# A ring of fourteen 1 MB slots, with at most four transfers in flight, in a weight-streaming kernel on eight cores

## The chip, the cores and the metric

The kernel runs on the 8 cores of one Trainium2 chip. The time is the device time of the slowest core, in microseconds. Every core works on its own part of the tokens and reads its own copy of all the weights; the cores exchange nothing.

## The reference

One layer of a decoder trunk is computed (DEPTH = 1), in float32: a sequence of 512 tokens with 2048 features, a Conformer convolution module, and a squared-ReLU MLP of width 8192, both pre-normed and modulated by vectors computed from `c`:

```python
cs = jax.nn.silu(c)
mod = cs @ ada_w[i] + ada_b[i]
sh1, sc1, g1, sh2, sc2, g2 = [m[:, None, :] for m in jnp.split(mod, 6, axis=-1)]
h = rms_norm(x, norm1_g[i]) * (1 + sc1) + sh1
...
u = h @ w_in + b_in
a, gt = jnp.split(u, 2, axis=-1)
u = a * jax.nn.sigmoid(gt)
... # causal depthwise convolution of width 31, + b_dw
u = jax.nn.silu(layer_norm(u, ln_g, ln_b))
return u @ w_out + b_out
...
x = x + g1 * y
h = rms_norm(x, norm2_g[i]) * (1 + sc2) + sh2
x = x + g2 * sq_relu_mlp(h, mlp_w1[i], mlp_w2[i])
return rms_norm(x, final_g)
```

The matrices are `ada_w` (2048 x 12288), `conv_w_in` (2048 x 4096), `conv_w_out` (2048 x 2048), `mlp_w1` and `mlp_w2` (2048 x 8192 each way): 285 MB together in float32, all of which every core reads once.

## The kernel before

Each core has 64 tokens, with 30 more ahead of them for the convolution. The host lays all weights out as one array, `stream[NU][128][4096]`: 136 units of 2 MB, in the order in which they are used. A unit is 128 partitions by 4096 floats, so each partition's row is 16 KB. `UNITS` names them: "ada" units hold two chunks of 128 outputs of the modulation, "in" and "out" units belong to the two matrices of the convolution module, "up" and "down" units to those of the MLP. The order is: 16 ada units; then for each of 8 blocks two in units and one ada; then ada and out units mixed; then up and down; and at the end 8 ada units for the gate `g2`.

The units go through a ring of `SLOTS` = 7 slots of 2 MB, `raw`. SP (SyncE) issues all transfers in stream order, from one queue. Before unit n it waits in `wait_used` until unit n - 7 has been used (L219, L197 to L203): the semaphore is `ada_used` for what DVE reads, `f32_used` for what PE reads directly, and `wlo_done` for what DVE and ACT split. Nothing else holds SP back. Each slot has one semaphore, `raw_in`, which rises by 16 with a transfer; the users wait for a multiple of 16 of it (`wait_unit`, L192).

The last four units (`TAIL_UNITS`) come in parts with a semaphore each, `tail_in`: seven halves of 1 MB, then 512, 256 and 256 KB (L224).

Who uses a unit:
- ada: DVE multiplies each half elementwise with `cs` and sums over the row (`product`, L572), one instruction of 128 x 2048 for each half.
- in and out: PE takes them as the moving operand in float32, eight matmuls of 512 columns to a unit, behind one wait for the unit.
- up and down: ACT rounds each half ("piece", `PIECE` = 2048) to `whi` (L406), DVE subtracts to get `wlo` (L681), and PE multiplies with both.

At the end of the stream DVE alternates between a product of the last ada units and the gated sum of a chunk (`gate_chunk`, L722); after the last part come the last gated sum, a square and a column sum, a root (L553), a reciprocal (L764), the scaling (L766) and three stores from SP (L227).

Of the kernel before, what the change touches and what calls it, by code (L numbers as in the profile page):

```python
# [20 lines left out]
F32 = mybir.dt.float32  # L21
# [4 lines left out]
P = 128  # L26
CORES = 8
D = 2048
# [11 lines left out]
ADA_PER_UNIT = UNIT // D  # L40
SLOTS = 7
PIECE = UNIT // 2
WS = 3
IN_BLOCKS = KC // 2
# [30 lines left out]

TAIL_UNITS = 4
TAIL = [(u, lo, D) for u in range(NU - TAIL_UNITS, NU) for lo in (0, D)][:-1]
TAIL += [(NU - 1, D, D // 2), (NU - 1, D + D // 2, D // 4), (NU - 1, D + 3 * D // 4, D // 4)]
LAST_PARTS = len(TAIL) - (ADA_PER_UNIT * TAIL_UNITS - 1)


PIECES = [(u, lo) for u in range(NU) if UNITS[u][0] in ("up", "down") for lo in (0, PIECE)]
UP_LAST = {UNITS[u][1]: p for p, (u, _) in enumerate(PIECES) if UNITS[u][0] == "up"}

# [10 lines left out]
def trunk_kernel(nc, x, c, par, stream, out):  # L95
    with ExitStack() as ctx:
# [6 lines left out]

        raw = sb("raw", [P, SLOTS, UNIT])
        with ExitStack() as early:
# [55 lines left out]
        raw_in = [sem(f"raw_in{i}") for i in range(SLOTS)]  # L161
        tail_in = [sem(f"tail_in{i}") for i in range(len(TAIL))]
        ones_set, ident_clear, ident_set, fold_set = sem("ones_set"), sem("ident_clear"), sem("ident_set"), sem("fold_set")
# [31 lines left out]
        def wait_used(eng, unit):  # L195

            kind = UNITS[unit][0]  # L197
            if kind == "ada":
                eng.wait_ge(ada_used, ADA_PER_UNIT * (index_of(("ada",), unit) + 1))
            elif kind in ("in", "out"):  # L200
                eng.wait_ge(f32_used, index_of(("in", "out"), unit) + 1)
            else:
                eng.wait_ge(wlo_done, max(p for p, q in enumerate(PIECES) if q[0] == unit) + 1)  # L203

# [7 lines left out]
        @block.sync  # L212
        def _(sp):
            sp.dma_start(crow[:], c.rearrange("(a n) -> a n", a=1)).then_inc(c_in, 16)
            sp.dma_start(xh[:], x).then_inc(x_in, 16)
            sp.dma_start(pr[:], par).then_inc(par_in, 16)
            for unit in range(NU):
                if unit >= SLOTS:
                    wait_used(sp, unit - SLOTS)  # L219
                if unit < NU - TAIL_UNITS:  # L220
                    sp.dma_start(slot(unit), stream[unit]).then_inc(raw_in[unit % SLOTS], 16)  # L221
                for i, (of, lo, n) in enumerate(TAIL):
                    if of == unit:
                        sp.dma_start(slot(unit)[:, lo:lo + n], stream[unit][:, lo:lo + n]).then_inc(tail_in[i], 16)  # L224
            for i, (a, b) in enumerate(STORES):
                sp.wait_ge(out_ready, i + 1)
                sp.dma_start(out[:, a * T:b * T].rearrange("p (k t) -> p k t", t=T), normed[:, a:b, :]).then_inc(out_done, 16)  # L227
            sp.wait_ge(out_done, 16 * len(STORES))

        @block.tensor  # L230
        def _(pe):
# [40 lines left out]
            for b in range(IN_BLOCKS):  # L272
                if b >= 2:
                    pe.wait_ge(rows_ready, b - 1)
                for k in range(KC):
                    unit = unit_at["in", b, k // 8]
                    if k % 8 == 0:
                        wait_unit(pe, unit)
                    if b == 0:
                        pe.wait_ge(h_ready, k + 1)  # L280
                    last = mm(ps[0:TH, IN_BANK[b % 2], :], h[:, k, :], slot(unit)[:, k % 8 * N:(k % 8 + 1) * N],
                              k == 0, k == KC - 1)
                    if k % 8 == 7:
# [23 lines left out]
            for q in range(ROW_UNITS):  # L307
                wait_unit(pe, unit_at["out", q])
                for kk in range(2):
                    k = 2 * q + kk  # L310
                    pe.wait_ge(z_ready, k + 1)
                    for n in range(NB):
                        lo = (kk * NB + n) * N
                        last = mm(ps[0:T, n, :], z[:, k, :], slot(unit_at["out", q])[:, lo:lo + N], k == 0)
                last.then_inc(f32_used, 1)
            pe.wait_ge(z_ready, KC)
            for n in range(NB):
                unit = unit_at["out", ROW_UNITS + n]
                wait_unit(pe, unit)
                for kk in range(8):  # L320
                    k = 2 * ROW_UNITS + kk
                    last = mm(ps[0:T, n, :], z[:, k, :], slot(unit)[:, kk * N:(kk + 1) * N], False, k == KC - 1)
# [4 lines left out]
                last.then_inc(f32_used, 1)  # L327
            turn_y(NB - 1)
# [4 lines left out]
            def products(p):  # L333

                unit, lo = PIECES[p]
                kind, j, half = UNITS[unit]
                for o in range(0, PIECE, N):
                    i = (lo + o) // N
# [21 lines left out]
            def high(p):  # L360
# [6 lines left out]
                for bank, stationary, o, first in products(p):  # L367
                    if kind == "up" and j == 0:
                        pe.wait_ge(h2_lo, (8 * half + (PIECES[p][1] + o) // N) + 1)
                    mm(ps[:, bank, :], stationary, whi[:, p % WS, o:o + N], first)  # L370

# [19 lines left out]
        def _(act):  # L391
# [9 lines left out]
            def split_hi(p):  # L401
                unit, lo = PIECES[p]
# [3 lines left out]
                act.activation(whi[:, p % WS, :], slot(unit)[:, lo:lo + PIECE], ACT.Copy).then_inc(whi_done, 1)  # L406

# [28 lines left out]
            def copy_rows(b):  # L436
                act.wait_ge(f32_used, 2 * b + 2)
# [38 lines left out]
            for n in range(NB):  # L476
                act.wait_ge(f32_used, 2 * IN_BLOCKS + ROW_UNITS + n + 1)
                if n >= 2:
# [77 lines left out]
        def _(dve):  # L556
# [121 lines left out]
            def split_lo(p):  # L678
                unit, lo = PIECES[p]
                dve.wait_ge(whi_done, p + 1)  # L680
                dve.tensor_tensor(wlo[:, p % WS, :], slot(unit)[:, lo:lo + PIECE], whi[:, p % WS, :].bitcast(F32),  # L681
                                  ALU.subtract).then_inc(wlo_done, 1)
# [47 lines left out]
            last = KC - 1  # L730
            first_tail = KC - ADA_PER_UNIT * TAIL_UNITS
            for k in range(last):
                if k < first_tail:
                    unit, lo = ada_units[ada_next[0] + k // ADA_PER_UNIT], k % ADA_PER_UNIT * D
                    wait_unit(dve, unit)
                else:
                    unit, lo, _ = TAIL[k - first_tail]
                    dve.wait_ge(tail_in[k - first_tail], 16)
                product(G2 + k, slot(unit)[:, lo:lo + D])
                if k > 0:  # L740
# [10 lines left out]

            for i in range(LAST_PARTS):
                t = len(TAIL) - LAST_PARTS + i
                unit, lo, n = TAIL[t]
                dve.wait_ge(tail_in[t], 16)
                product(G2 + last + i, slot(unit)[:, lo:lo + n], n, lo - D)
                if i == 0:
# [80 lines left out]
```

## Time and profile before

| | |
|---|---|
| median of 3 runs | 862.79 us (860.22 to 864.67) |
| span of the profiled execution, slowest core (core 2) | 860.6 us |
| spans of the eight cores | 852.1 to 860.6 us |
| PE, DVE, ACT busy | 540.7 (63%), 642.6 (75%), 325.6 (38%) us |
| read from HBM by a core | 286.38 MB |
| mean rate over the span | 334 GB/s |
| transfers of the stream | 132 of 2 MB, 7 of 1 MB, 3 smaller |
| DMA packets | 21197 |

The span is from the first to the last instruction of a core, in one execution taken with the profiler. Times in the views below count from its start. The page gives the busy time of each engine; "DMA" is the mean busy share of the core's 16 DMA engines, and GB/s is what they moved. The windows give, for a stretch of time, its length, then for each of PE, PEld (weight load), DVE, ACT and POOL the busy time and number of instructions, then the granted TensorE clock, the DMA share and the GB/s. "SPq" is SP's instruction queue; its issue of a transfer is not the transfer, and "landing" is when the transfer's semaphore is complete. The chain that ended last is followed back from the last instruction, at each step to what released it.

### The profile page before, as it was taken

To read this page: it belongs to the slowest core of one execution; us is meant where nothing else is said; L and a number is where in the kernel's file an instruction comes from. 1 tells how busy PE (TensorE), PEld (TensorE's weight loads), DVE (VectorE), ACT (ScalarE), POOL (GpSimd) and SP (SyncE) were. 2 spreads that over 40 slices of the span, in tenths; PEclk is the share of its full clock that TensorE was granted. 3 is DMA by queue.
4 is the path that set the end of the run, shared out by engine and by line. 5 is a ranking of instruction groups with operands and counts; after the bars stand their busy time and mean duration, and the time that the engine had idled before them with its cause. 6 is when DMAs were issued, how large, how long until landed. Compare 5 with 4: busy or idle time off the path is not lost.

```text
span 860.6 us, 5427 instructions; the slowest of 8 cores (852.1 to 860.6 us)
## 1 busy us (share of the span) xinstructions
PE 540.7 (63%) x1800; PEld 304.2 (35%) x1800; DVE 642.6 (75%) x974; ACT 325.6 (38%) x367; POOL 0.7 (0%) x6
## 2 busy tenths in 40 slices
PE   6000059878983444558778888777777777777722
PEld 4000023333431111113456555454444555544511
DVE  0976726899889995445388888786777777777888
ACT  3211100000001400000367776666666575767522
POOL 0000000000000000000000000000000000000000
PEclk9999999999997687679799999999999989999955
DMA  8999999999999999999999999999999999999992
GB/s 265 334 340 341 342 336 339 342 343 339 341 342 342 343 340 342 347 337 349 345 342 345 337 345 343 339 345 342 345 342 341 338 340 341 343 344 340 344 343 100
DMA packets 21197, 287.25 MB, mean 334 GB/s; under 512 B 2353, under 2 KB 2737, under 8 KB 3377
## 3 DMA queue, kind: packets, MB, share of 16 engines
q1 hardware_dynamic: 21170, 286.92, 97.7%
q8 instruction: 14, 0.23, 0.1%
q14 instruction: 13, 0.11, 0.0%
HBM read 286.38 MB, written 0.52 MB: 333 GB/s over the span
## 4 chain that ended last, share of the span: by engine, by line
DMA 59%; DVE 24%; PE 8%; ACT 5%; issue 4%; SPq 1%; DVEq 0%; ACTq 0%
DMA raw<-stream 59%; DVE wlo L681 9%; PE ps L233 8%; DVE raw L572 7%; DVE conv L619 5%; ACT whi L406 4%; SPq L221 0%; ACT relu L515 0%; DVE x L722 0%; DVE h L695 0%; DVE conv L616 0%; DVE u L603 0%; DVE normed L689 0%; DVE centred L646 0%; DVE centred L641 0%
## 5 line engine op out<-in xcount | busy, mean ns | idle before, releaser
L681 DVE TENSOR_TENSOR wlo<-raw,whi 128x2048 fp32r<-128x2048 f32 x128 | 288.1, 2287 | 80.4 <-ACT whi L406 80.0
L406 ACT ACTIVATE whi<-raw 128x2048 fp32r<-128x2048 f32 x128 | 239.4, 1906 | 97.1 <-DMA raw<-stream 93.9
L572 DVE SCALAR_TENSOR_TENSOR raw<-raw,cs 128x2048 f32<-128x2048 f32 (+1 forms) x98 | 216.1, 2243 | 65.2 <-DMA raw<-stream 65.0
L233 PE MATMUL ps<-raw,h 128*94 128x512 f32 x256 | 123.3, 635 | 114.2 <-DMA raw<-stream 114.2
L233 PEld LDWEIGHTS ps<-raw,h 128*94 128x94 f32 x256 | 42.8, 173 | 184.0 <-issue 176.8
L233 PE MATMUL ps<-raw,z 128*64 128x512 f32 x128 | 71.0, 711 | 56.0 <-DMA raw<-stream 49.5
L233 PE MATMUL ps<-wlo,hid 128*128 128x512 f32 x256 | 77.6, 426 | 37.3 <-DVE wlo L681 35.7
L233 PE MATMUL ps<-wlo,h 128*128 128x512 f32 x256 | 78.4, 429 | 26.7 <-DVE wlo L681 24.3
L619 DVE SCALAR_TENSOR_TENSOR conv<-u,pr,conv 128x64 f32<-128x64 f32 x480 | 94.7, 274 | 0.0
L233 PE MATMUL ps<-whi,h 128*128 128x512 f32 x256 | 74.0, 412 | 15.1 <-ACT whi L406 8.8
L233 PE MATMUL ps<-whi,hid 128*128 128x512 f32 x256 | 74.0, 412 | 10.8 <-ACT whi L406 10.3
L233 PEld LDWEIGHTS ps<-wlo,hid 128*128 128x128 f32 x256 | 44.8, 193 | 68.8 <-DVE wlo L681 62.0
L233 PEld LDWEIGHTS ps<-wlo,h 128*128 128x128 f32 x256 | 45.2, 194 | 58.4 <-DVE wlo L681 51.3
L233 PEld LDWEIGHTS ps<-whi,h 128*128 128x128 f32 x256 | 48.4, 196 | 32.5 <-ACT whi L406 13.8
L233 PEld LDWEIGHTS ps<-whi,hid 128*128 128x128 f32 x256 | 46.6, 193 | 27.6 <-ACT whi L406 9.5
L233 PEld LDWEIGHTS ps<-raw,z 128*64 128x64 f32 x128 | 19.6, 163 | 102.6 <-issue 56.4
L480 ACT ACTIVATE rows<-ps 64x512 f32<-64x512 f32 x4 | 2.4, 590 | 116.6 <-PE ps L233 116.6
L440 ACT ACTIVATE rows<-ps 94x512 f32<-94x512 f32 x8 | 4.7, 592 | 87.1 <-PE ps L233 87.1
L427 ACT ACTIVATE modb<-mod,b1p,pr 128x1 f32<-128x1 f32 x16 | 6.2, 387 | 76.1 <-DVE raw L572 76.1
L233 PE MATMUL ps<-relu,ones 128*128 128x64 f32 x32 | 10.7, 437 | 28.0 <-ACT relu L536 28.0
L233 PE MATMUL ps<-conv,ones 128*128 128x94 f32 (+1 forms) x64 | 12.7, 363 | 21.8 <-ACT conv L453 18.3
L447 ACT ACTIVATE gate<-ps,pr 128x94 f32<-128x94 f32 x16 | 4.5, 335 | 53.9 <-PE ps L233 53.9
(74 smaller groups left out, 241.0 us busy)
## 6 DMA issues: line engine op xcount, KB each, us to landing
raw<-stream SPq DMA_DIRECT2D x132, 2048.0 KB, 36.0
raw<-stream SPq DMA_DIRECT2D x7, 1024.0 KB, 33.3
xh<-x SPq DMA_DIRECT2D x1, 752.0 KB, 6.0
raw<-stream SPq DMA_DIRECT2D x1, 512.0 KB, 33.6
raw<-stream SPq DMA_DIRECT2D x2, 256.0 KB, 27.0
out<-normed SPq DMA_DIRECT2D x2, 192.0 KB, 1.9
pr<-par SPq DMA_DIRECT2D x1, 383.0 KB, 7.5
out<-normed SPq DMA_DIRECT2D x1, 128.0 KB, 1.7
```

The source lines that it names most:

```text
L233: return pe.matmul(to, stationary, moving, start=first, stop=last, skip_group_check=True)
L406: act.activation(whi[:, p % WS, :], slot(unit)[:, lo:lo + PIECE], ACT.Copy).then_inc(whi_done, 1)
L427: act.activation(modb[:, SC1 + k:SC1 + k + 1], mod[:, SC1 + k:SC1 + k + 1], ACT.Identity, scale=col("norm1_g", k), bias=b1p[:, k:k + 1]).t ...
L440: act.activation(rows[0:TH, b % 2, :], ps[0:TH, IN_BANK[b % 2], :], ACT.Copy).then_inc(rows_ready, 1)
L447: ins = act.activation(gate[:, b % 2, i, :], turned(TURN_BANK[b % 2], 4, TH)[:, 2 + i, :], ACT.Sigmoid, bias=col("b_in", KC + 2 * b + i))
L480: act.activation(rows[0:T, n % 2, :], ps[0:T, n, :], ACT.Copy).then_inc(y_rows, 1)
L572: dve.scalar_tensor_tensor(source, source, 1.0, cs[:, at:at + n], ALU.mult, ALU.mult, accum_out=mod[:, column:column + 1]).then_inc(ada_us ...
L619: ins = dve.scalar_tensor_tensor(acc, src, tap, acc, ALU.mult, ALU.add)
L681: dve.tensor_tensor(wlo[:, p % WS, :], slot(unit)[:, lo:lo + PIECE], whi[:, p % WS, :].bitcast(F32), ALU.subtract).then_inc(wlo_done, 1)
```

## The change

The ring becomes fourteen slots of 1 MB. `slot`, `wait_part` (in place of `wait_unit`) and `wait_used` take a unit and a half, and every user waits for and releases a half. The source is the same array; a half is 8 KB of each 16 KB row. SP issues 271 halves and then the last half in three parts (512, 256, 256 KB), and for half `part` it waits for two things: that half part - 14 has been used, and that half part - 4 has landed. So at most `IN_FLIGHT` = 4 transfers are under way at once. The three last parts follow one another without a wait. The seven halves of the old tail are now ordinary halves of the ring. The computation and its order on PE, ACT and DVE are the same; `f32_used` counts halves.

```diff
-SLOTS = 7
 PIECE = UNIT // 2
+SLOTS = 14
+IN_FLIGHT = 4
...
-        raw = sb("raw", [P, SLOTS, UNIT])
+        raw = sb("raw", [P, SLOTS, PIECE])
...
-        def slot(unit):
-            return raw[:, unit % SLOTS, :]
-
-        def wait_unit(eng, unit):
-            eng.wait_ge(raw_in[unit % SLOTS], 16 * (unit // SLOTS + 1))
+        def slot(unit, half):
+            return raw[:, (2 * unit + half) % SLOTS, :]
+
+        def wait_part(eng, unit, half):
+            part = 2 * unit + half
+            eng.wait_ge(raw_in[part % SLOTS], 16 * (part // SLOTS + 1))
...
-            for unit in range(NU):
-                if unit >= SLOTS:
-                    wait_used(sp, unit - SLOTS)
-                if unit < NU - TAIL_UNITS:
-                    sp.dma_start(slot(unit), stream[unit]).then_inc(raw_in[unit % SLOTS], 16)
-                for i, (of, lo, n) in enumerate(TAIL):
-                    if of == unit:
-                        sp.dma_start(slot(unit)[:, lo:lo + n], stream[unit][:, lo:lo + n]).then_inc(tail_in[i], 16)
+            for part in range(NPART):
+                unit, half = part // 2, part % 2
+                if part >= SLOTS:
+                    wait_used(sp, (part - SLOTS) // 2, (part - SLOTS) % 2)
+                if part >= IN_FLIGHT:
+                    wait_part(sp, (part - IN_FLIGHT) // 2, (part - IN_FLIGHT) % 2)
+                if part < NPART - 1:
+                    sp.dma_start(slot(unit, half), stream[unit][:, half * PIECE:(half + 1) * PIECE]
+                                 ).then_inc(raw_in[part % SLOTS], 16)
+            for i, (lo, n) in enumerate(LAST_SPLIT):
+                sp.dma_start(slot(NU - 1, 1)[:, lo:lo + n], stream[NU - 1][:, PIECE + lo:PIECE + lo + n]
+                             ).then_inc(last_in[i], 16)
...
-                    unit = unit_at["in", b, k // 8]
-                    if k % 8 == 0:
-                        wait_unit(pe, unit)
+                    unit, half = unit_at["in", b, k // 8], k % 8 // 4
+                    if k % 4 == 0:
+                        wait_part(pe, unit, half)
...
             def split_hi(p):
-                unit, lo = PIECES[p]
-                wait_unit(act, unit)
+                unit, half = PIECES[p]
+                wait_part(act, unit, half)
...
-                    wait_unit(dve, unit)
                     for i, a in enumerate(UNITS[unit][1]):
-                        product(a, slot(unit)[:, i * D:(i + 1) * D])
+                        wait_part(dve, unit, i)
+                        product(a, slot(unit, i))
```

## Rows read from the trace of the kernel before

**Rows 1.** The page: DMA share and GB/s of the span in 40 equal slices.

```profile
DMA  8999999999999999999999999999999999999992
GB/s 265 334 340 341 342 336 339 342 343 339 341 342 342 343 340 342 347 337 349 345 342 345 337 345 343 339 345 342 345 342 341 338 340 341 343 344 340 344 343 100
```

**Rows 2.** The page: the chain that ended last, shares of the span by engine.

```profile
DMA 59%; DVE 24%; PE 8%; ACT 5%; issue 4%; SPq 1%; DVEq 0%; ACTq 0%
```

**Rows 3.** SP's waits (us, times, longest); L221's issues (ns min/median/max) and landings.

```profile
SPq L221 <- DVE wlo L681: 353.5, 61, 12.5
...
L221 SPq DMA_DIRECT2D raw<-stream x132: 327/328/1184, 2.0 to 793.0; - x132
...
DMA to landing us min/median/max: 14.1/36.0/48.1
```

**Rows 4.** Spans and mean TensorE clock of cores 2 and 4.

```profile
core 2: 860.6 us, clock 0.910
...
core 4: 857.1 us, clock 0.901
```

**Rows 5.** Windows of all cores: core 0 (three stretches) and core 7 (one).

```profile
60.00:800.00 740.00, 504.84 (x1676) 282.81 (x1676) 561.67 (x878) 293.19 (x283) 0.00 (x0) 0.92 1.00 343
800.00:812.00 12.00, 9.81 (x55) 7.32 (x54) 9.63 (x9) 6.31 (x10) 0.00 (x0) 1.00 1.00 347
820.00:835.00 15.00, 4.13 (x12) 3.00 (x12) 14.27 (x19) 4.15 (x18) 0.00 (x0) 0.50 1.00 346
...
820.00:835.00 15.00, 4.14 (x12) 3.01 (x12) 13.89 (x19) 4.15 (x18) 0.00 (x0) 0.50 1.00 343
```

**Rows 6.** The same view: core 4, then core 5, 820 to 835.

```profile
820.00:835.00 15.00, 3.94 (x12) 2.81 (x12) 13.14 (x16) 3.46 (x15) 0.00 (x0) 0.50 0.99 330
...
820.00:835.00 15.00, 4.13 (x12) 3.00 (x12) 13.37 (x19) 4.15 (x18) 0.00 (x0) 0.50 1.00 334
```

**Rows 7.** Line 224, the tail: issues (ns; first and last start) and landings.

```profile
L224 SPq DMA_DIRECT2D raw<-stream x10: 327/486/5135, 799.6 to 826.5; - x10
...
DMA to landing us min/median/max: 24.9/33.1/35.8
```

**Rows 8.** The same view: core 2, the end of the stream.

```profile
838.00:840.00 2.00, 0.52 (x2) 0.50 (x2) 2.00 (x4) 0.69 (x3) 0.00 (x0) 0.50 0.93 307
840.00:842.00 2.00, 0.28 (x2) 0.12 (x1) 2.00 (x4) 0.63 (x3) 0.00 (x0) 0.50 0.75 301
842.00:844.00 2.00, 0.57 (x2) 0.38 (x2) 2.00 (x4) 0.21 (x2) 0.00 (x0) 0.50 0.43 178
844.00:846.00 2.00, 0.69 (x2) 0.50 (x2) 2.00 (x2) 0.55 (x3) 0.00 (x0) 0.50 0.28 112
846.00:848.00 2.00, 0.69 (x2) 0.50 (x2) 2.00 (x4) 0.69 (x3) 0.00 (x0) 0.50 0.13 52
848.00:850.00 2.00, 0.69 (x2) 0.50 (x2) 2.00 (x5) 0.69 (x3) 0.00 (x0) 0.50 0.06 24
850.00:852.00 2.00, 0.17 (x1) 0.17 (x2) 2.00 (x4) 0.67 (x3) 0.00 (x0) 0.50 0.03 13
```

**Rows 9.** The same view: core 4, the end of the stream.

```profile
838.00:840.00 2.00, 0.69 (x2) 0.50 (x2) 0.82 (x4) 0.69 (x3) 0.00 (x0) 0.50 0.95 321
840.00:842.00 2.00, 0.00 (x0) 0.00 (x0) 2.00 (x3) 0.13 (x1) 0.00 (x0) 0.50 0.89 328
842.00:844.00 2.00, 0.69 (x2) 0.50 (x2) 1.15 (x2) 0.56 (x3) 0.00 (x0) 0.50 0.60 244
844.00:846.00 2.00, 0.28 (x2) 0.28 (x2) 2.00 (x5) 0.69 (x3) 0.00 (x0) 0.50 0.33 130
846.00:848.00 2.00, 0.41 (x2) 0.22 (x2) 2.00 (x4) 0.18 (x1) 0.00 (x0) 0.50 0.07 27
```

**Rows 10.** Timeline of DVE on core 2: one of the last full products.

```profile
849.00 2.28 DVE L572 SCALAR_TENSOR_TENSOR raw<-raw,cs 128x2048 f32<-128x2048 f32 x1
```

**Rows 11.** Line 227, the stores of the output: time to landing.

```profile
DMA to landing us min/median/max: 1.7/1.9/2.0
```

More of the change, by code:

```diff
@@ L73 @@
 NU = len(UNITS)
[L76 to L82, printed above, removed]
+NPART = 2 * NU
+LAST_SPLIT = ((0, D // 2), (D // 2, D // 4), (3 * D // 4, D // 4))
+LAST_PARTS = len(LAST_SPLIT)
+PIECES = [(u, lo) for u in range(NU) if UNITS[u][0] in ("up", "down") for lo in (0, 1)]
 UP_LAST = {UNITS[u][1]: p for p, (u, _) in enumerate(PIECES) if UNITS[u][0] == "up"}
@@ L161, in trunk_kernel @@
         raw_in = [sem(f"raw_in{i}") for i in range(SLOTS)]
-        tail_in = [sem(f"tail_in{i}") for i in range(len(TAIL))]
+        last_in = [sem(f"last_in{i}") for i in range(LAST_PARTS)]
         ones_set, ident_clear, ident_set, fold_set = sem("ones_set"), sem("ident_clear"), sem("ident_set"), sem("fold_set")
@@ L275, in _ @@
                 for k in range(KC):
-                    unit = unit_at["in", b, k // 8]
-                    if k % 8 == 0:
-                        wait_unit(pe, unit)
+                    unit, half = unit_at["in", b, k // 8], k % 8 // 4
+                    if k % 4 == 0:
+                        wait_part(pe, unit, half)
                     if b == 0:
                         pe.wait_ge(h_ready, k + 1)
-                    last = mm(ps[0:TH, IN_BANK[b % 2], :], h[:, k, :], slot(unit)[:, k % 8 * N:(k % 8 + 1) * N],
+                    last = mm(ps[0:TH, IN_BANK[b % 2], :], h[:, k, :], slot(unit, half)[:, k % 4 * N:(k % 4 + 1) * N],
                               k == 0, k == KC - 1)
-                    if k % 8 == 7:
+                    if k % 4 == 3:
                         last.then_inc(f32_used, 1)
@@ L318, in _ @@
                 unit = unit_at["out", ROW_UNITS + n]
-                wait_unit(pe, unit)
                 for kk in range(8):
                     k = 2 * ROW_UNITS + kk
-                    last = mm(ps[0:T, n, :], z[:, k, :], slot(unit)[:, kk * N:(kk + 1) * N], False, k == KC - 1)
+                    if kk % 4 == 0:
+                        wait_part(pe, unit, kk // 4)
+                    last = mm(ps[0:T, n, :], z[:, k, :], slot(unit, kk // 4)[:, kk % 4 * N:(kk % 4 + 1) * N], False,
+                              k == KC - 1)
+                    if kk % 4 == 3:
+                        last.then_inc(f32_used, 1)
                     if kk == 3 and n >= 1:
@@ L326, in _ @@
                         x1_sums(n - 2)
-                last.then_inc(f32_used, 1)
             turn_y(NB - 1)
@@ L333, in products @@
             def products(p):
-                unit, lo = PIECES[p]
+                unit, part = PIECES[p]
                 kind, j, half = UNITS[unit]
                 for o in range(0, PIECE, N):
-                    i = (lo + o) // N
+                    i = (part * PIECE + o) // N
                     if kind == "up":
@@ L401, in split_hi @@
             def split_hi(p):
-                unit, lo = PIECES[p]
-                wait_unit(act, unit)
+                unit, half = PIECES[p]
+                wait_part(act, unit, half)
                 if p >= WS:
                     act.wait_ge(piece_used, p - WS + 1)
-                act.activation(whi[:, p % WS, :], slot(unit)[:, lo:lo + PIECE], ACT.Copy).then_inc(whi_done, 1)
+                act.activation(whi[:, p % WS, :], slot(unit, half), ACT.Copy).then_inc(whi_done, 1)
             act.wait_ge(c_spread, 1)
@@ L678, in split_lo @@
             def split_lo(p):
-                unit, lo = PIECES[p]
+                unit, half = PIECES[p]
                 dve.wait_ge(whi_done, p + 1)
-                dve.tensor_tensor(wlo[:, p % WS, :], slot(unit)[:, lo:lo + PIECE], whi[:, p % WS, :].bitcast(F32),
+                dve.tensor_tensor(wlo[:, p % WS, :], slot(unit, half), whi[:, p % WS, :].bitcast(F32),
                                   ALU.subtract).then_inc(wlo_done, 1)
@@ L730, in _ @@
             last = KC - 1
-            first_tail = KC - ADA_PER_UNIT * TAIL_UNITS
             for k in range(last):
[L733 to L739, printed above, removed]
+                unit = ada_units[ada_next[0] + k // ADA_PER_UNIT]
+                wait_part(dve, unit, k % 2)
+                product(G2 + k, slot(unit, k % 2))
                 if k > 0:
@@ L750, in gate_part @@
                 return gated(last, mod[:, G2 + last + i:G2 + last + i + 1])
[L752 to L756, printed above, removed]
+            for i, (lo, n) in enumerate(LAST_SPLIT):
+                dve.wait_ge(last_in[i], 16)
+                product(G2 + last + i, slot(NU - 1, 1)[:, lo:lo + n], n, lo)
                 if i == 0:
```

21 lines of the change are left out of this document (10 added, 11 removed).

## The prediction

> **What bounds the kernel now.** I read the page first: DVE is the busiest engine on paper, but the 16 DMA engines are at their full share from the first slice to the last but one, at 336 to 349 GB/s [rows 1]. The chain that ended last says the same: 59% of it is the stream's transfers [rows 2]. So the time is the bytes of the stream over the rate, plus what comes after its last byte. SP never lets the queue run short: a 2 MB transfer lands 36.0 us (median) after its issue, and 14.1 us in the worst case [rows 3]. At 342 GB/s [rows 1] 2 MB (2.097 million bytes) take 6.13 us and 1 MB takes 3.07 us, so some six units are queued, and never fewer than two.
>
> Then I looked at the end of the stream, in windows of 2 us. On core 2, the slowest, the DMA share does not fall from 1.00 to 0 at once: it is 0.93 in 838 to 840, 0.75, 0.43, 0.28, 0.13, 0.06, and 0.03 in 850 to 852 [rows 8]. A staircase like this means that the 16 engines, each with its part of every transfer, are not in step: the first has finished its part of the stream about 839, the last near 851.5. A transfer counts as landed when its semaphore has all its 16 (the waits are on multiples of 16), that is when the last engine has done its part: the consumers see the slowest engine. Core 4 falls from 0.95 to 0.07 between 838 and 848 [rows 9]. The area under the shares gives the mean engine's finish: core 2: 838 + 2 x (0.93 + 0.75 + 0.43 + 0.28 + 0.13 + 0.06 + 0.03) = 843.2; core 4: 838 + 2 x (0.95 + 0.89 + 0.60 + 0.33 + 0.07) = 843.7. The last engine is 8 us behind the mean on core 2 and 4 us behind on core 4. The spans, 860.6 and 857.1 [rows 4], stand some 9 us behind these last bytes. The mean engines of both are within 0.5 us of each other. Core 2 is slowest because one of its engines straggles, not because it has less bandwidth.
>
> **The change part by part.**
>
> Ring of 14 x 1 MB for 7 x 2 MB: same bytes, same order, each half released when its own half has been used. Waits for half units let DVE, ACT and PE start up to 3.07 us earlier on a first half. While the DMA share is 1.00 that buys nothing: whoever starts earlier waits for the next half, and the stream sets the pace. At the end, the last four units already come in halves and parts, and the three last parts stay what they were. Cost and gain: 0. If the DMA queue did run dry somewhere, this finer release would be the part that helps; [rows 3] say it doesn't.
>
> Some 270 transfers in place of 142: an issue is 0.33 us (median) of SP's time, and SP only waits otherwise (353.5 us of it behind the split on DVE alone [rows 3]). 270 x 0.33 = 89 us of 860: hidden on SP. Behind SP's waiting instruction stand only later transfers and the stores, and these come after all of the stream.
>
> The new wait: a transfer is issued only when all but three have landed. What would be late is the next transfer, on each of the 16 engines. The engine that is last still has three transfers of its own queued, 3 x 3.07 = 9.2 us of work; from issue to landing a store of 192 KB takes 1.9 us [rows 11], which bounds the time from the wait's end to first bytes at under 2. So the slowest engine never runs dry. The ring's slots do not block it either: before, a unit issued had always at least 14.1 us of queue ahead of it and in it, and four 1 MB pieces are 4 x 3.07 = 12.3. Cost on the slowest engine: 0.
>
> A rule speaks against this part: the Trainium skill (DMA: Bandwidth & Descriptors, Anatomy of one DMA) puts about 2.0 us of fixed time on every DMA. With nothing to hide it, 130 more transfers would by this page add 260 us; the queue of three more transfers is there to cover it, and the trace has a share of 1.00 throughout with transfers queued.
>
> What the wait does to the fast engines is the point of the change. An engine can be at most three transfers ahead of the last one: 9.2 us less the restart of up to 1.9, some 7.5 us from first to last. On core 2 this distance is about 12.5 us now (839 to 851.5), on core 4 about 8. So the limit bites on core 2, hardly on core 4. A fast engine that stands idle gives its share of the memory to others, or doesn't. If it all goes to the others, the mean finish stays at 843.2, half of 7.5 is about 4, and core 2's last byte comes at 847.2 in place of 851.5: then core 4 is slowest, with 857.1, a gain of 3.5 us. If none does, the last engine runs just as it ran, and the gain is 0. The rows lie between: with 0.75 of the engines busy, core 2 moved 301 GB/s, 25.1 per busy engine (301 / (0.75 x 16)) against 21.4 with all (342 / 16), but with 0.93 busy only 307, which is 20.6 [rows 8]; core 4 with 0.89 busy has 328, 23.0 each [rows 9]. I take 2.5 of the 3.5.
>
> The Trainium skill (HBM Reference, Specifications) gives each of the two cores of a memory domain about 358 GB/s when both stream; the measured 342 is 4% below. If that memory limit were all, idle engines would cost nothing, and the sum would take the whole 3.5.
>
> The 1 MB shape: each partition's row is 8 KB, every second 8 KB of a 16 KB row, for the whole stream, where now it is 16 KB at a time. The tail already moves so: its seven 1 MB pieces and three smaller ones are issued from 799.6 on and land some 33 us later [rows 7], so from 820 to 835 nearly all that moves is in 8 KB rows. The eight cores then have 346, 346, 344, 347, 330, 334, 344, 343: mean 341.8 (the first, the fifth, the sixth and the last of the eight stand in [rows 5, 6]). From 60 to 800 each has 342 or 343, mean 342.75, and from 800 to 812, with 16 KB rows, 341 to 348, mean 345 (core 0: 343 and 347 [rows 5]). So the 8 KB rows cost between nothing and (345 - 341.8) / 345 = 0.9%. On the 840 us of the stream 0.3% is 2.4 us and 0.9% is 8 us; I take 2.4, against the long stretch, since the short windows scatter by more than this (330 to 347). Below nothing: 0.3% of gain is inside that scatter too, -2.4 us.
>
> After the last byte: DVE's product of 2.28 us [rows 10] is shorter than the 3.07 us of a landing, so it keeps up; its last products run back to back from 849.00 on, as the last pieces land close together. With engines nearer in step this backlog is perhaps 0.5 us less; I leave it out.
>
> **Sum.** 860.6 (span of the profiled execution) - 2.5 + 2.4 = 860.5. The median of the runs, 862.8, is 2.2 above that span and the runs reach to 864.7. The worst straggler of eight cores sets each of them, and the limit trims the worst most, so I carry 1 of the 2.2: 861.5, which is 0.15% below 862.8.
>
> **The rivals.**
>
> Faster: idle time of fast engines goes wholly to the slow, and the 8 KB rows cost nothing. 860.6 - 3.5 = 857.1, and the median's distance shrinks to nothing: 857, perhaps 854.5 with the -2.4. For it: 25.1 GB/s per engine when a quarter is idle. Against: 20.6 at 0.93.
>
> Slower: the 8 KB rows (or twice the transfers) do cost the stream its 0.9%. One mechanism, in the stream itself, on all cores from first to last byte: 860.6 - 2.5 + 8 + 1 to 2 = 867 to 870. It decides from a loss of some 0.8% in GB/s on: below that the straggler's gain and the 0.5% that a measurement of this kernel can tell from no change swallow it. For it: cores 4 and 5 at 330 and 334 in that window. Against: six others at 343 to 347.
>
> The change does not do what it says: the limit rarely binds, since most cores' engines are within 8 us anyway, and the stragglers are moments, not laggards. Then only the rows' cost is left: 862.8 + 0 to 2.4, 863 to 865.
>
> The queue runs dry after all, by a restart far longer than the store shows. Each microsecond by which it overruns 9.2 would be paid 270 times; nothing in the rows speaks for it.
>
> **How the numbers follow.** Forecast 861.5 with 0.32; the limit that doesn't bind 0.20 (863 to 865, no change too); faster rival 0.27; slower rival 0.19; dry queue 0.02. The range takes in the faster rival's low end and the slower one's high end: 854 to 870. Faster by over 0.5% (below 858.5): 0.28. Within 0.5%: 0.50. Slower by over 0.5% (above 867.1): 0.22. (The forecast and the limit that doesn't bind have 0.52 together; 0.02 of it runs over the edges.)
>
> **What would show it.** The transfers' time to landing falls from 36 us to about 12. The DMA share stays at 0.98 to 1.00, dipping slightly in the later slices where fast engines stand idle; the GB/s in 60 to 800 tells the cost of the shape (341 or more: as I say; 339 or less: the slower rival). At the end, the share falls to zero within some 7 us on every core, and the spans of the eight cores draw together, from 8.5 us apart to within 5. The prediction is wrong if the share falls well below 0.98 (redistribution fails or the queue dries), if the rate moves by over 1% either way, or if the last bytes still straggle by 12 us.

## The result and the profile after

The changed kernel took 863.9 us (median; 862.06 to 865.38), the kernel before 861.4 us (855.6 to 865.51) in the same comparison. The ratio is 1.0037, with a 95% interval of 1.0022 to 1.0051: slower by a little, where the forecast had a hair faster, 861.5 against 862.8. It lies inside the stated range of 854 to 870 and within 0.5%. The runs also lie closer (3.3 us from end to end in place of 9.9), and the fastest runs of before are gone.

The page of the changed kernel: DMA share and GB/s in 40 slices, the DMA queue, the chain, the issues of 1 MB.

```profile
DMA  8999999999999999999999999999999999999994
GB/s 279 341 347 345 328 344 346 345 330 342 342 341 333 344 337 343 340 339 343 336 334 341 341 342 342 336 341 341 343 340 341 345 337 337 339 332 332 340 342 138
...
q1 hardware_dynamic: 40178, 286.93, 98.1%
...
DMA 82%; DVE 9%; PE 5%; ACT 2%; issue 2%; SPq 0%; DVEq 0%; ACTq 0%
...
raw<-stream SPq DMA_DIRECT2D x271, 1024.0 KB, 12.3
```

Against [rows 1] the share is the same, and many slices have 330 to 340 GB/s where before nearly all had 339 to 345. The chain now puts 82% on the stream's transfers (59% [rows 2]): more of the path is shown as waiting for landings, though the stream set the pace before as well. The row of the queue has its packets, MB and the time that the packets took, as a share of 16 engines' span. That time is 0.981 x 862.3 = 845.9 us for 286.9 MB. Before it was

```profile
q1 hardware_dynamic: 21170, 286.92, 97.7%
```

of 860.6, so 840.8 us for the same bytes: each engine is at work for 5.1 us longer.

Windows from 60 to 800 us, changed kernel, cores 0 and 2 (last columns: clock, DMA share, GB/s):

```profile
60.00:800.00 740.00, 500.87 (x1674) 280.39 (x1675) 560.30 (x876) 296.77 (x281) 0.00 (x0) 0.92 1.00 339
...
60.00:800.00 740.00, 502.48 (x1673) 281.28 (x1674) 560.39 (x876) 296.12 (x281) 0.00 (x0) 0.92 1.00 339
```

The eight cores have 339, 339, 339, 340, 339, 340, 340, 340: mean 339.5, where before it was 342.75. That is 0.95% less.

Issues in the stream's line (ns min/median/max; time to landing), then SP's waits (us, times, longest):

```profile
L225 SPq DMA_DIRECT2D raw<-stream x271: 327/328/815, 2.0 to 837.6; - x136
...
DMA to landing us min/median/max: 9.1/12.3/17.2
```

```profile
SPq L191 <- DMA raw<-stream: 698.6, 258, 4.9
SPq L225 <- DMA raw<-stream: 32.3, 10, 6.5
...
SPq L225 <- DVE wlo L688: 1.6, 5, 0.4
```

The landing time is 12.3 us, as the limit asks (36.0 before [rows 3]). SP waits 698.6 us in the new wait, and 1.6 us for the release of what DVE splits, 353.5 before: nearly always the limit holds SP back, and not the ring.

The end of the stream on core 2, in windows of 2 us, and spans of cores:

```profile
844.00:846.00 2.00, 0.59 (x2) 0.40 (x2) 2.00 (x3) 0.10 (x2) 0.00 (x0) 0.50 0.97 215
846.00:848.00 2.00, 0.69 (x2) 0.50 (x2) 1.13 (x2) 0.67 (x3) 0.00 (x0) 0.50 0.85 296
848.00:850.00 2.00, 0.14 (x1) 0.15 (x1) 1.71 (x4) 0.65 (x3) 0.00 (x0) 0.50 0.37 145
850.00:852.00 2.00, 0.54 (x2) 0.35 (x2) 1.54 (x1) 0.04 (x1) 0.00 (x0) 0.50 0.07 28
852.00:854.00 2.00, 0.69 (x2) 0.50 (x2) 2.00 (x4) 0.69 (x3) 0.00 (x0) 0.50 0.02 8
```

```profile
core 0: 861.9 us, clock 0.901
core 1: 860.3 us, clock 0.899
core 2: 862.3 us, clock 0.904
...
core 7: 859.5 us, clock 0.905
```

The staircase of [rows 8] is shorter: 0.97, 0.85, 0.37, 0.07, 0.02. Its area gives the mean engine's finish at 846 + 2 x (0.85 + 0.37 + 0.07 + 0.02) = 848.6, and the last bytes come near 853, some 4.4 us behind it (8 before). The mean is 5.4 us later than the 843.2 of before, and the distance of the last engine 3.9 us shorter (8.3 to 4.4), so the last bytes come 1.5 us later; the span grew by 1.7. The spans of the eight cores lie within 2.8 us of one another, 8.5 before.

### The profile page after: what moved, and what is told of

The parts are those of the page before. It is cut to its first block, busy times and chain, and to the rows that moved or that the text cites. A ratio compares the mean times of both kernels' runs of the same rounds, so it can differ in the third digit from the quotient of the medians.

```text
span 862.3 us, 5823 instructions; the slowest of 8 cores (859.5 to 862.3 us)
## 1 busy us (share of the span) xinstructions
PE 537.6 (62%) x1800; PEld 305.8 (35%) x1800; DVE 647.9 (75%) x974; ACT 328.6 (38%) x367; POOL 0.7 (0%) x6
## 4 chain that ended last, share of the span: by engine, by line
DMA 82%; DVE 9%; PE 5%; ACT 2%; issue 2%; SPq 0%; DVEq 0%; ACTq 0%
DMA raw<-stream 82%; DVE wlo L688 5%; PE ps L238 5%; DVE raw L579 3%; ACT whi L413 1%; DVE h L702 0%; ACT cs L417 0%; DVE normed L696 0%; DVE h L599 0%; ACT relu L522 0%; DMA crow<-c 0%; ACT conv L420 0%; DVE hid L714 0%; ACT h L507 0%; SPq L191 0%
## 5 line engine op out<-in xcount | busy, mean ns | idle before, releaser
L688 DVE TENSOR_TENSOR wlo<-raw,whi 128x2048 fp32r<-128x2048 f32 x128 | 291.3, 2290 | 76.3 <-ACT whi L413 75.8
L413 ACT ACTIVATE whi<-raw 128x2048 fp32r<-128x2048 f32 x128 | 242.5, 1910 | 81.6 <-DMA raw<-stream 74.6
L238 PE MATMUL ps<-wlo,h 128*128 128x512 f32 x256 | 76.5, 421 | 30.1 <-DVE wlo L688 29.6
L238 PE MATMUL ps<-whi,hid 128*128 128x512 f32 x256 | 74.0, 411 | 12.1 <-ACT whi L413 12.0
L238 PE MATMUL ps<-whi,h 128*128 128x512 f32 x256 | 74.4, 415 | 10.1 <-DVE h L702 6.5
## 6 DMA issues: line engine op xcount, KB each, us to landing
raw<-stream SPq DMA_DIRECT2D x271, 1024.0 KB, 12.3
```

What stands on the lines that cost most here:

```text
L238: return pe.matmul(to, stationary, moving, start=first, stop=last, skip_group_check=True)
L413: act.activation(whi[:, p % WS, :], slot(unit, half), ACT.Copy).then_inc(whi_done, 1)
L688: dve.tensor_tensor(wlo[:, p % WS, :], slot(unit, half), whi[:, p % WS, :].bitcast(F32), ALU.subtract).then_inc(wlo_done, 1)
```

## The experiments

Two theories: the rows (8 KB pieces make the transfers themselves slower), and the limit (holding transfers back costs rate). The runs came in four sets, each on one chip with the kernel before beside it; the first and the fourth were on the same chip. The chips differ by more than the effect (the kernel before took 875 us on two of them, 862 on the third), so ratios and traces are compared on one chip only. "Rate" is the mean over the eight cores of the GB/s from 60 to 800 us, in one execution; the one kernel that was profiled twice on a chip (e4 and e9) has 335.5 and 335.9. "Spread" is the distance between the longest and the shortest span of the eight cores, as the median over a kernel's runs.

### First set

**No limit, e1.** The changed kernel without its new wait.

```diff
-                if part >= IN_FLIGHT:
-                    wait_part(sp, (part - IN_FLIGHT) // 2, (part - IN_FLIGHT) % 2)
```

> The changed kernel with the wait for landing left out: fourteen 1 MB slots, up to 14 transfers under way, rows of 8 KB as in the changed kernel. Theory A, the rows (8 KB pieces make every engine's packets dearer, whatever is under way): the rate between 60 and 800 us stays near 340 GB/s and the stragglers of the kernel before come back on top, so it is slower than the changed kernel, ratio to before 1.006 to 1.010 (866 to 870 us), with spans of the cores spread by 5 us or more. Theory B, the limit (fast engines stand idle and their time goes to nobody): the rate is back at 342 to 343 GB/s and the time is that of before, ratio 0.998 to 1.002. Half of each (half the loss from the rows, half from the limit): 341 GB/s, ratio 1.003 to 1.006.

Measured: ratio 1.0005 (0.9984 to 1.0026), rate 336.0. As a time it is what the theory of the limit asked. Its rate is not: the kernel before has 338.6 on this chip (c5 below), 0.8% more. Time and rate part because the cores of e1 are closer together: over all runs the mean span of a core is 3.1 us longer than before (871.6 against 868.5), the median time only 0.7 us. The spread is 5.1 us against 9.6 of the kernel before, and its 12 runs lie between 874.2 and 877.3 us, without any limit.

**Limit of two 2 MB units, e2.** The kernel before with

```diff
+                if unit >= 2:
+                    if unit - 2 < NU - TAIL_UNITS:
+                        wait_unit(sp, unit - 2)
+                    else:
+                        sp.wait_ge(tail_in[2 * (unit - 2 - (NU - TAIL_UNITS)) + 1], 16)
```

> The kernel before with only the limit: its seven 2 MB slots and 16 KB rows, but SP waits before each unit until all but one of those already issued have landed, so at most two units, 4 MB, are under way, as many bytes as in the changed kernel. The spread between first and last engine is then held to 6.13 us less the restart, some 4.5 us. Theory A (rows): the rate stays at 342 to 343 GB/s, the last bytes come close together, and the kernel is faster than before by the trimmed straggler, ratio 0.993 to 0.998. Theory B (limit): the fast engines idle more than in the changed kernel, since the spread is tighter; the rate falls to 338 or below and the ratio is 1.004 to 1.010.

Measured: ratio 1.0082 (1.0048 to 1.0116), rate 333.75, the slowest result of all. The rate is that of an execution of 887.4 us, where the median is 882.4. The limit costs on 16 KB rows too, in the time of all its runs. The forecast gain from trimmed laggards is not there; the spread is 14.8 us.

**Contiguous halves, e3.** The changed kernel, with each 1 MB half in one piece in HBM.

```diff
-                    sp.dma_start(slot(unit, half), stream[unit][:, half * PIECE:(half + 1) * PIECE]
+                    sp.dma_start(slot(unit, half), stream[unit][half]
...
-    stream = np.empty((NU, P, UNIT), np.float32)
+    stream = np.empty((NU, 2, P, PIECE), np.float32)
```

> The changed kernel with the weights laid out so that each 1 MB half is one contiguous stretch of HBM, in place of every second 8 KB of a 2 MB stretch; transfers, limit and row size are the same. If the loss comes from skipping every second 8 KB in HBM, the rate returns to 342 or more and the ratio to before is 0.995 to 1.000. If it comes from the size of the rows or from the limit, nothing moves: 339 to 340 GB/s, ratio 1.002 to 1.006.

Measured: 1.0037 (1.0016 to 1.0058), rate 334.9: nothing recovered. Skipping every second 8 KB in HBM is not the cause. Against e1, which has no limit and the old layout, it takes 878.4 us in place of 875.9, and its spread is 7.0 us in place of 5.1.

**2 MB transfers of 8 KB rows, e4.** The kernel before on that layout, no limit.

```diff
-                    sp.dma_start(slot(unit), stream[unit]).then_inc(raw_in[unit % SLOTS], 16)
+                    sp.dma_start(slot(unit).rearrange("p (h n) -> p h n", h=2),
+                                 stream[unit].rearrange("h p n -> p h n")).then_inc(raw_in[unit % SLOTS], 16)
```

> The kernel before, its seven 2 MB slots, one transfer for each unit and no limit, but with the two halves of a unit laid out apart in HBM, so that every transfer moves 256 rows of 8 KB in place of 128 rows of 16 KB. Theory A (rows): 40 thousand packets in place of 21 thousand, the rate between 60 and 800 falls to 340 to 341 and the ratio is 1.004 to 1.010. Theory B (limit), or if the number of transfers counts and not that of rows: the rate stays at 342 to 343, ratio 0.998 to 1.002.

Measured: 1.0047 (1.0023 to 1.0070), rate 335.5. So the rows (8 KB each, and twice as many packets) cost time by themselves. Neither theory alone holds. The spread is 6.4 us: it falls with the rows too, with 2 MB transfers and no limit.

### Second set

**The kernel before again, c1, and the changed kernel again, c2.**

> The kernel before, unchanged, beside the next three on one chip: its ratio to itself says what this comparison can tell (0.998 to 1.002 expected), and its trace gives the rate, the spans and the end of the stream that the others' traces are held against. Every theory expects the same of it.

> The changed kernel, unchanged, on the same chip as the kernel before: ratio 1.002 to 1.006 as in its own comparison. The theory that the earlier runs leave (the limit lowers the rate more than it trims the laggard) expects 0.3 to 1.1% fewer GB/s between 60 and 800 us than the kernel before in this same set, a fall of the DMA share at the end within 4 to 6 us, and last bytes later than before. The theory of the rows expects the same here; the two are told apart by the runs with other limits.

Measured: c1 has 0.9988 (0.9964 to 1.0013) to itself. c2 has 1.0003 (0.9984 to 1.0021), less than its first comparison. The rates are 343.1 and 340.9, so the loss of 0.65% is there again. Windows of c1, cores 0 and 7; of c2, cores 0 and 7:

```profile
60.00:800.00 740.00, 516.56 (x1664) 282.78 (x1664) 557.66 (x876) 291.63 (x283) 0.00 (x0) 0.90 1.00 341
...
60.00:800.00 740.00, 511.86 (x1696) 287.93 (x1696) 567.02 (x881) 296.43 (x283) 0.00 (x0) 0.92 1.00 344
```

```profile
60.00:800.00 740.00, 507.55 (x1681) 284.80 (x1682) 562.74 (x877) 298.13 (x282) 0.00 (x0) 0.91 1.00 341
...
60.00:800.00 740.00, 507.81 (x1684) 286.79 (x1684) 564.27 (x877) 298.80 (x283) 0.00 (x0) 0.91 1.00 341
```

In c1 the first two cores have 341 and the other six 343 or 344; in c2 all eight have 340 or 341. Spans of c1 (cores 1 and 7), of c2 (cores 1, 2 and 7):

```profile
core 1: 864.3 us, clock 0.885
...
core 7: 848.4 us, clock 0.905
```

```profile
core 1: 856.8 us, clock 0.903
core 2: 859.7 us, clock 0.910
...
core 7: 858.5 us, clock 0.897
```

The execution of c1 is the longest of its 12. In these two executions the slowest core gains 4.6 us (864.3 to 859.7), and the core that was fastest loses 10.1 (848.4 to 858.5). The time is that of the slowest core, so the loss of rate and the shorter tail of the slowest core about cancel.

**Limit of three, e5.** `IN_FLIGHT = 3`.

> The changed kernel with IN_FLIGHT = 3 in place of 4: engines may be two transfers apart, 6.1 us less the restart, some 4.5 us, and the laggard is held as close as in the limit with two 2 MB units, but with twice as many transfers of half the size. If the limit is what costs time, it costs more here: ratio 1.006 to 1.012, rate 1 us or more per 100 us of stream below the changed kernel. If it is the rows, nothing moves: 1.002 to 1.006.

Measured: 1.0019 (1.0004 to 1.0035), rate 339.0 against 340.9 with four. Window of core 0, then the page's span and queue:

```profile
60.00:800.00 740.00, 515.01 (x1684) 283.89 (x1684) 563.24 (x875) 298.17 (x282) 0.00 (x0) 0.91 1.00 340
```

```profile
span 863.3 us, 5823 instructions; the slowest of 8 cores (857.7 to 863.3 us)
...
q1 hardware_dynamic: 40178, 286.93, 98.6%
```

The DMA share stays at 1.00 and the rate falls. The packets took 0.986 x 863.3 = 851.2 us on the slowest core; with the limit of four, by this row of c2 and its span of 859.7, 843.4:

```profile
q1 hardware_dynamic: 40178, 286.93, 98.1%
```

The share shows no idle time: the engines are busy for longer with the same bytes. The ratio fell short of the 1.006 expected, and the rate fell by 0.6% where 1% or more was expected.

**Late limit, e6.** The kernel before with e2's wait for the last 30 units alone (`if unit >= NU - 30`).

> The kernel before, with 16 KB rows and seven 2 MB slots, and a limit of two units under way for the last 30 units alone (some 190 us of 860). Fast engines must then stand idle until the laggards have come close. If the time they leave goes to the laggards, the last byte comes about where the mean engine's came, and the kernel is faster: ratio 0.994 to 0.998. If it goes to nobody, the laggards end when they would have ended anyway: 0.999 to 1.002, with the fall at the end within 3 to 5 us. If the wait itself slows the engines (by putting them in step), the last 190 us lose a per cent or two: 1.002 to 1.005.

Measured: 1.0041 (1.0008 to 1.0073). Where the limit sets in, core 7 (share and GB/s last):

```profile
620.00:640.00 20.00, 15.72 (x62) 10.72 (x61) 15.87 (x9) 12.04 (x9) 0.00 (x0) 0.95 0.99 341
...
650.00:655.00 5.00, 3.83 (x14) 2.55 (x15) 3.91 (x4) 4.15 (x3) 0.00 (x0) 1.00 0.80 269
655.00:660.00 5.00, 3.99 (x16) 2.32 (x14) 3.49 (x2) 2.41 (x2) 0.00 (x0) 1.00 0.35 151
660.00:665.00 5.00, 3.48 (x13) 2.24 (x14) 4.49 (x2) 3.86 (x3) 0.00 (x0) 1.00 0.33 88
665.00:670.00 5.00, 4.38 (x17) 2.99 (x18) 4.49 (x2) 4.33 (x4) 0.00 (x0) 1.00 0.85 298
```

Here one can read what becomes of idle time. From 650 to 670 the share of core 7 is 0.80, 0.35, 0.33, 0.85, so 5 x (0.20 + 0.65 + 0.67 + 0.15) = 8.4 us of its engines is idle. The bytes that it did not move, against 341 GB/s, are (4 x 341 - 269 - 151 - 88 - 298) x 5 / 341 = 8.2 us. But the mean hides two opposite things. At a share of 0.35 its busy engines move 151 / (16 x 0.35) = 27.0 GB/s each, against 21.3 with all at work; in the next window, as the idle ones are filled again, 88 / (16 x 0.33) = 16.7. And core 6 beside it, on its own clock:

```profile
650.00:655.00 5.00, 3.14 (x12) 1.63 (x10) 3.12 (x3) 3.71 (x2) 0.00 (x0) 1.00 0.67 239
655.00:660.00 5.00, 3.99 (x16) 2.67 (x16) 2.94 (x2) 2.84 (x2) 0.00 (x0) 1.00 0.54 170
660.00:665.00 5.00, 3.93 (x11) 2.77 (x10) 4.63 (x3) 3.27 (x3) 0.00 (x0) 0.66 0.99 374
665.00:670.00 5.00, 4.11 (x22) 3.23 (x21) 2.02 (x3) 2.97 (x4) 0.00 (x0) 1.00 0.96 367
```

While core 7 is mostly idle, core 6 moves 374 and 367 GB/s, where it had 342 from 620 to 640. Core 5 does the same beside core 4 (397 GB/s from 655 to 660, where core 4 has a share of 0.23). So idle time does go to others, in the same core and in the core beside it. It is little in sum: the two cores are idle for 8.4 + 4.2 = 12.6 us and their missing bytes are worth 11.4. After that, from 680 to 840, the limit is in force all the time and the eight cores have a mean of 337 GB/s, against 339.5 in the same stretch of c1. The ratio is that of the third reading of the expectation, that the wait itself costs, though its interval reaches down into the second. At the end, core 7 again, then core 6:

```profile
846.00:848.00 2.00, 0.41 (x2) 0.42 (x2) 2.00 (x4) 0.69 (x3) 0.00 (x0) 0.50 1.02 430
848.00:850.00 2.00, 0.27 (x2) 0.08 (x1) 2.00 (x5) 0.47 (x3) 0.00 (x0) 0.50 0.97 391
850.00:852.00 2.00, 0.69 (x2) 0.50 (x2) 2.00 (x1) 0.23 (x1) 0.00 (x0) 0.50 0.37 141
852.00:854.00 2.00, 0.72 (x3) 0.53 (x3) 2.00 (x7) 1.03 (x5) 0.00 (x0) 0.50 0.00 0
...
844.00:846.00 2.00, 0.69 (x2) 0.50 (x2) 2.00 (x6) 0.69 (x3) 0.00 (x0) 0.50 0.04 13
```

The fall is quick, and it is late: the last bytes of core 7 come near 852. The 430 and 391 GB/s, with a share near 1, come when core 6 has finished its stream: the slowest core already gets what its neighbour leaves.

### Third set

**The kernel before c3, no limit e7, limit of eight e8, the changed kernel c4**, all on one chip. e8 is `IN_FLIGHT = 8`; e7 is e1 again.

> The kernel before, unchanged, beside the next three on one chip, for the rate of each core between 60 and 800 us and the end of the stream on this chip; ratio to itself 0.998 to 1.002.

> Fourteen 1 MB slots without the limit, now with the trace of the kernel before on the same chip beside it. The mean rate of the eight cores fell by 0.7% from the kernel before to the changed kernel on the chip of the last set (343 to 340.6 GB/s). If the 8 KB rows take most of it, the mean rate here is 0.4 to 0.7% below that of the kernel before, and the time is above that of the changed kernel or equal to it, since the laggards are still there: ratio 1.001 to 1.006. If the limit takes most of it, the rate is within 0.2% of before, and so is the time: 0.998 to 1.002.

> The changed kernel with IN_FLIGHT = 8: engines may be seven transfers apart, 21.5 us less the restart, which the spreads seen in the kernel before (6 to 15 us) never reach. It should behave as the kernel without the limit, to 0.2%, if only the engines' distance matters. If a shallower queue by itself costs rate, whatever the distance, it lies between the kernel without the limit and the changed one.

> The changed kernel, unchanged, on the same chip as the three above: ratio 1.000 to 1.005 from its two earlier comparisons (1.0037 and 1.0003), mean rate 0.7 to 1.0% below the kernel before, cores' spans within 3 us of one another. Against the kernel without the limit, the difference is the limit's own: if the limit takes most of the rate, 0.4% or more below it.

| kernel | rate | ratio to before | spread, us |
|---|---|---|---|
| c3, before | 338.1 | 1.0019 (0.9989 to 1.0049) | 8.7 |
| e7, 1 MB, no limit | 336.1 | 1.0015 (0.9991 to 1.0039) | 5.5 |
| e8, 1 MB, limit 8 | 336.1 | 1.0023 (1.0001 to 1.0046) | 4.7 |
| c4, 1 MB, limit 4 | 335.25 | 1.0024 (0.9999 to 1.0048) | 6.8 |

Windows of c3 (core 0), e7 (core 0) and c4 (cores 0 and 7):

```profile
60.00:800.00 740.00, 497.55 (x1644) 277.90 (x1644) 552.52 (x874) 286.38 (x280) 0.00 (x0) 0.91 1.00 339
```

```profile
60.00:800.00 740.00, 495.57 (x1652) 275.00 (x1652) 556.54 (x872) 291.81 (x279) 0.00 (x0) 0.92 1.00 337
```

```profile
60.00:800.00 740.00, 495.32 (x1647) 274.98 (x1648) 554.84 (x872) 291.24 (x278) 0.00 (x0) 0.92 1.00 336
...
60.00:800.00 740.00, 498.06 (x1653) 275.00 (x1654) 557.11 (x873) 292.96 (x279) 0.00 (x0) 0.92 1.00 337
```

In the rates, 0.6% goes with the 1 MB shape, nothing with a limit that the engines' distance never reaches, and 0.25% more with the limit of four. Single cores scatter by 1 GB/s and more (core 7 of c4 has 337), so it is the mean of eight that says this, and the 0.25% is only twice what e4 and e9 lie apart (e3 against e1, with another layout, has 0.3%). The times do not split: all four intervals overlap, the kernel before against itself included. Two of the expectations of c4 came out, the ratio and the rate, and one did not: its spans lie 7.0 us apart in the profiled execution, not 3. The kernel without a limit has the smaller spread.

Read at the end of the stream, on the slowest core of each execution, the limit does what it is for and gains nothing. Without it (e7, core 7) the share is 0.73, 0.31, 0.12, 0.06, 0.05 in the windows of 2 us from 856 to 866: the mean engine ends at 858.5 and the last near 865.6, 7 us behind. With it (c4, core 4) the share is 0.89, 0.87, 0.10, 0.04 from 858 to 866: the mean engine ends at 861.8 and the last near 865.4, under 4 us behind. The leaders ended 3 us later, and the last engine when it ended without the limit. This is one execution of each; the medians of all runs, 876.4 and 876.7 us, say the same of the time.

### Fourth set

**The kernel before c5, 8 KB rows again e9 (e4's kernel), limit of three 2 MB units e10** (e2's wait with 3 in place of 2).

> The kernel before, unchanged, beside the next two: its rate of every core between 60 and 800 us and its spread at the end are what the two are held against. Ratio to itself 0.998 to 1.002.

> Seven slots, 2 MB transfers as many as before, no limit, rows of 8 KB (the two halves of a unit apart in HBM). If the rows, or the packets, are what costs the rate, the mean of the eight cores between 60 and 800 us is 0.5 to 0.7% below the kernel before in this set, as it was with fourteen 1 MB slots and no limit (336.1 against 338.1). If it is the number of transfers and of semaphore increments that costs, the rate is within 0.2% of before.

> The kernel before, 16 KB rows and 2 MB slots, with SP holding each unit until all but two of those already issued have landed: at most three units, 6 MB, under way, engines at most 12.3 us less the restart apart, some 10.5 us. Spreads of 10 to 15 us in the slowest cores of before are cut, those of 6 to 9 us are not touched. If trimming the worst laggard is worth its idle time, the runs lose their upper end and the ratio is 0.995 to 0.999. If the laggard ends when it would have ended anyway, 0.999 to 1.002. If the limit puts the engines in step at a cost, as the limit of two units did, 1.002 to 1.005 with 0.2% or more off the rate.

Measured: c5 0.9999 (0.9970 to 1.0029), rate 338.6. e9 1.0053 (1.0025 to 1.0080), rate 335.9, 0.8% less with as many transfers as before. So it is the rows (or their packets, 38066 against 21170, which no run separates from them), and not the number of transfers. Its spread is 5.4 us against 10.1 of c5. Core 0 of c5, then of e9:

```profile
60.00:800.00 740.00, 505.69 (x1620) 274.80 (x1620) 545.45 (x869) 281.51 (x276) 0.00 (x0) 0.90 1.00 338
```

```profile
60.00:800.00 740.00, 500.90 (x1631) 279.05 (x1632) 548.03 (x870) 281.93 (x274) 0.00 (x0) 0.90 1.00 336
```

e10: 1.0041 (1.0015 to 1.0068), rate 337.4. The limit on 16 KB rows that was to cut only the widest spreads is slower as well. Cores 0 and 4:

```profile
60.00:800.00 740.00, 504.48 (x1656) 283.62 (x1657) 556.00 (x876) 288.73 (x279) 0.00 (x0) 0.91 1.00 339
...
60.00:800.00 740.00, 492.11 (x1617) 272.62 (x1618) 544.13 (x869) 279.61 (x275) 0.00 (x0) 0.92 1.00 333
```

Core 4 lost most, 1.8% against c5, and with 878.1 us it was the slowest; cores 0 to 2 have 339 as before. The spread is 12.1 us. No version beat the kernel before.

## Why the prediction was wrong

- **What bounds the kernel: right.** The stream does, before and after. The time of the slowest core does not follow the rate alone, though: e1 and e9 have the same rate on the same chip (336.0, 335.9), and ratios of 1.0005 and 1.0053.
- **Ring, earlier starts, SP's issues.** SP's 271 issues at 0.33 us were hidden, as counted. The Trainium skill (DMA: Bandwidth & Descriptors, Anatomy of one DMA) gives its 2.0 us of fixed time for the GpSimd path; for these transfers from SP nothing like the 260 us shows, with 5.1 us of packet time added. The difference of e1 and e9, some 0.4%, is that of fourteen 1 MB slots and seven of 2 MB at the same rows; the prediction put it at 0, and what makes it was not tried.
- **The limit as the source of the gain: this step failed.** The prediction said that what the wait does to the fast engines "is the point of the change", took 2.5 us of a possible 3.5 for it on core 2, and 1.2 us more off the median, as "the limit trims the worst most". The shorter distance came: 8.3 to 4.4 us on core 2, and spans within 2.8 us. The mean finish went from 843.2 to 848.6, and core 2 alone would allow the reading that the rows took these 5 us and the limit gave its whole gain. The runs with the limit as the only difference do not: on one chip (e7 and c4) the mean engine of the slowest core ended 3.3 us later with it and the last one at the same time, and the medians are 876.4 us without the limit (874.3 to 878.3) and 876.7 with it (874.2 to 880.1). The gain was none, in place of 3.7 us. Nor is the closing up of the cores the limit's work alone: in the first and third set the spread falls from 9.6 and 8.7 us to 5.1 and 5.5 with 8 KB rows in 1 MB pieces and no limit, and it is larger with the limit of four (7.0 and 6.8). Only the second set's chip has it smaller still with a limit (3.4 us). There, as in the first comparison, the kernel without one was not run.
- **Why the limit gains nothing: in part open.** The prediction had written "Cost on the slowest engine: 0", and asked where the time of idle engines goes. It leaned on 25.1 GB/s per busy engine at the end of the stream; core 3, beside core 2, was itself down to a share of 0.40 in that window. e6 shows that engines do run faster beside idle ones (27.0 GB/s in place of 21.3 in the same core, 374 in place of 342 for the whole core beside it), and that of 12.6 us of idle time only about 1 came back; the window in which the engines are filled again is slow (16.7). By the Trainium skill (HBM Reference, Specifications) a core gets about 358 GB/s when both of a domain stream; the 374 and the 430 GB/s of e6, beside a core that was mostly idle or done, fit such a share. In the changed kernel the share is 1.00, so it has little idle time to hand on: with tighter limits the packets take longer (e5: 851.2 us of packet time against 843.4). Whether that is the slow start of an engine that had to wait, or engines in step that hinder one another, no run tells.
- **The 8 KB rows: mis-sized.** 2.4 us was taken, from 0.3% against the long stretch; the runs show 0.6% (e7 against c3) and 0.8% (e9 against c5) of the rate, 5 to 7 us on the mean engine. The upper bound from the same rows, 0.9% and 8 us, was nearer. The slower rival named this mechanism. Its rate came (0.95% less), its time did not, since the cores closed up at the same time; and its sum, 860.6 - 2.5 + 8 + 1 to 2, is 867 to 868, not up to 870.
- **The sum.** On the profiled core the mean engine ended 5.4 us later and the last was 3.9 us closer to it, 1.5 us later in all. The prediction had -2.5 and +2.4, and -1.2 for the median, 1.3 us of gain; the medians of the comparison are 2.5 us apart the other way. Both misses, of the limit and of the rows, made the forecast too fast; that 863.9 still lies inside the range is owed in part to luck, as the rows brought the cores together, which the prediction did not have. The runs do lie closer, but from below: the highest barely moved (865.51 to 865.38), the lowest rose by 6.5 us. e1 and e7 show that this too comes without a limit (3.1 and 4.1 us from end to end in 12 runs each).

Shown: the 8 KB rows cost 0.6 to 0.8% of the rate; the same rows bring the cores closer together without a limit; a limit of four gains nothing over none, and limits of three 1 MB pieces, or of two or three 2 MB units, were slower than the kernel before (e5, e2, e10). Open: why a limit lowers the rate while the share stays at 1.00, and why 8 KB rows bring the cores together.

## What to carry to other kernels

When all DMA engines are busy and the last one ends late, don't expect a gain from holding the leaders back: their lead is real work done, and here no limit beat the kernel without one. Keep the longest contiguous rows that the buffer allows for a stream that sets the pace; a short window at the end of a run is too noisy to price a change of 1% in it. And where the time is that of the slowest core, read mean and laggard apart: here a gain of 4 us in one hid most of a loss of 5 in the other. Try the parts of a change apart: the closing up that the limit was meant for came without it.

## What the runs showed of the hardware

- With rows of 8 KB in place of 16 KB, 2 MB transfers in both, the rate of a core fell from 338.6 to 335.9 GB/s with all eight cores streaming.
- With three 1 MB transfers under way the rate was 339.0, with four 340.9 (one chip); with eight and with up to fourteen 336.1, with four 335.25 (another chip): four, and even three, are enough to keep a share of 1.00, and the rate is lower all the same.
- Beside idle engines a busy one moved up to 27.0 GB/s in place of 21.3 (e6, core 7), and a core whose neighbour had finished moved 430 GB/s in place of 341 (e6, cores 7 and 6).
- The kernel before took 861 to 862 us in its first comparison and in the second set, and 875 us on the two other chips, with rates of 343 and 338 to 339 GB/s: this kernel's time differs by 1.5% from chip to chip.
